# Own DeltaNet states by affine maps made ahead of the recurrence; held rows, outputs and differences moved behind its last step

## The diff under test

For every chunk and head, two matrices of 64x64 are made ahead of the chain (`span_map`): `solved` by `kbg`, and `solved` by `vb`. With them a step of the chain is `SB[n+1] = egl SB[n] + map_b - map_a SB[n]`. PE does one set of four matmuls a step (`step`), with no difference `r` in it. DVE makes `carry = egl SB[n] + map_b` (two operations) and subtracts PE's product (one). Eight maps of 128x512 cover the four tiles (two for each); ScalarE (ACT) copies each out of PSUM (`take_maps`). Four maps are made ahead of C's outputs from its states, four behind the steps 0 to 3. C's products inside the chunks are cut in four pieces behind the steps 4, 5, 7 and 9 and go to `J`. The held rows, the outputs from the states, `r` (four operations of 128x256 where there were sixteen of 32x256) and `delta_within` of all tiles stand behind the last step. The DVE operations between steps stand behind the steps 3, 11 and 14, where they stood behind 2, 4 and 5.

```diff
+            def span_map(i):
+                t, added = divmod(i, 2)
+                if i >= 4:
+                    need(pe, "maps_ready", 4)
+                for n, pair, odd in SPREAD:
+                    if n // PER_TILE == t:
+                        _, c, ps, _ = place(n)
+                        u, to = t * H + 2 * pair + odd, i % 4 * P + pair * D
+                        lhs, rhs = (solved[ps, u, :], vb[ps, t, odd, pair, :]) if added else (kbg[ps, u, :], solved[ps, u, :])
+                        last = mm(T[odd * D:(odd + 1) * D, c, to:to + D], lhs, rhs, start=True, stop=True)
+                done(last, "maps_ps")
+
+            def step(n):
+                t, c, _, _ = place(n)
+                need(pe, "maps_ready", 2 * t + 2)
+                need(pe, "SB_ready", n) if n else None
+                for pair, odd, d in HEADS:
+                    last = mm(K[d, n % 2, pair * D:(pair + 1) * D], maps[2 * t][d, c, pair * D:(pair + 1) * D],
+                              SB[d, n, pair, :], start=True, stop=True)
+                done(last, "step_ps")
+
+            def outputs(t):
+                need(pe, "r_ready", t) if t else need(pe, "maps_ready", 2 * NT)
+                chunks = range(t * PER_TILE, (t + 1) * PER_TILE)
+                by_head(queried, D, lambda d, pair, _, tokens: kvc[d, pair, tokens], lambda d, pair, n, _: SB[d, n, pair, :],
+                        chunks)
+                done(by_head(held, D, lambda d, pair, n, _: kbgT[d, 2 * t + pair, place(n)[2]],
+                             lambda d, pair, n, _: SB[d, n, pair, :], chunks), "held_ps")
...
+            for i in range(4):
+                span_map(i)
             need(pe, "tmp_ready", PRE_LEVELS)
             need(pe, "qg_ready")
             done(by_head(J, D, lambda d, pair, _, tokens: qg[d, pair, tokens], lambda d, pair, n, _: SC[d, n, pair, :]), "oSC_ps")
...
+            WITHIN = {4: range(0, 4), 5: range(4, 8), 7: range(8, 12), 9: range(12, OWN_UNITS)}
             for n in range(OWN_CHUNKS):
-                t, c, ps, _ = place(n)
-                need(pe, "SB_ready", 2 * n) if n else None
-                for pair, odd, d in HEADS:
-                    last = mm(held[ps, odd, pair * D:(pair + 1) * D], kbgT[d, 2 * t + pair, ps], SB[d, n, pair, :],
-                              start=True, stop=True)
-                done(last, "held_ps")
...
+                step(n)
+                if n < 4:
+                    span_map(4 + n)
...
+                if n in WITHIN:
+                    last = c_within(WITHIN[n])
...
+            for t in range(NT):
+                outputs(t)
+                if t:
+                    delta_within(t - 1)
+            done(delta_within(3), "oMB_ps")
...
+            def take_maps(first):
+                need(act, "maps_ps", first + 4)
+                for i in range(4):
+                    done(do(maps[first + i], T[:, :, i * P:(i + 1) * P], ACT.Copy), "maps_ready")
...
                 for pair in range(2):
-                    done(stt(SB[:, n + 1, pair, :], SB[:, n, pair, :], egl[:, 2 * t + pair, c:c + 1], dS[:, pair, :], M, A),
-                         "SB_ready")
+                    done(stt(carry[:, pair, :], SB[:, n, pair, :], egl[:, 2 * t + pair, c:c + 1],
+                             maps[2 * t + 1][:, c, pair * D:(pair + 1) * D], M, A), "carry_ready")
+                need(dve, "carry_ready", 2 * n + 2)
+                need(dve, "step_ps", n + 1)
+                done(tt(SB[:, n + 1, :, :].rearrange("p a d -> p (a d)"), carry[:, :, :].rearrange("p a d -> p (a d)"),
+                        K[:, n % 2, 0:2 * D], SUB), "SB_ready")
```

## The program it belongs to

```python
def step(s, xs):
    q_n, k_n, u_n, w_n, gc_n, qk_n = xs
    v_new = u_n - jnp.einsum('bhcd,bhde->bhce', w_n, s)
    o = (jnp.einsum('bhcd,bhde->bhce', q_n * jnp.exp(gc_n)[..., None], s)
         + jnp.einsum('bhij,bhje->bhie', qk_n, v_new))
    g_last = gc_n[..., -1]
    s = (s * jnp.exp(g_last)[..., None, None]
         + jnp.einsum('bhcd,bhce->bhde', k_n * jnp.exp(g_last[..., None] - gc_n)[..., None], v_new))
    return s, o
```

## Baseline

| | us |
|---|---|
| Median of three runs | 1357.49 (1356.78 to 1361.28) |
| The profiled execution, its own time | 1370.0 |
| Its span on the slowest core, core 4 | 1368.0 |
| The other cores' spans | 1338.6 to 1359.6 |
| The mixers' chain and tail on core 4 | 1098.07 to 1154.26 |

### Its profile

How to read it: one execution, slowest core, us unless ns; L and a number is a source line. 1 busy time by engine, 2 the same in 40 slices (tenths; PEclk the granted TensorE clock), 3 DMA queues, 4 the chain that set the end, 5 groups by cost and what they waited for, 6 DMA issues and landing times. The chain is left out here.

```text
span 1368.0 us, 46091 instructions; the slowest of 8 cores (1338.6 to 1368.0 us)
## 1 busy us (share of the span) xinstructions
PE 1195.4 (87%) x20819; PEld 1038.7 (76%) x20819; DVE 601.1 (44%) x1339; ACT 463.1 (34%) x986; POOL 281.4 (21%) x296
## 2 busy tenths in 40 slices
PE   2699898999999999999999999699876575799976
PEld 2588788889999999999999998577665564556744
DVE  3753554455353453543535310424146343626544
ACT  3634333443334334333343221412163100604522
POOL 0240342141241221312403100010023220200121
PEclk9799999999999999999999999899965555559978
DMA  7611102102113111022020115460000011833541
GB/s 200 167 51 64 34 34 64 34 34 63 49 34 79 34 48 52 31 79 49 33 79 19 60 36 163 131 203 2 4 6 6 4 33 46 276 108 95 178 120 63
DMA packets 76576, 98.05 MB, mean 72 GB/s; under 512 B 12771, under 2 KB 64329, under 8 KB 76246
## 3 DMA queue, kind: packets, MB, share of 16 engines
q1 hardware_dynamic: 72800, 89.72, 22.2%
q0 software_dynamic: 2272, 5.02, 1.0%
q10 hardware_dynamic: 1310, 0.37, 0.1%
HBM read 80.17 MB, written 15.48 MB: 70 GB/s over the span
## 5 line engine op out<-in xcount | busy, mean ns | idle before, releaser
L1660 PE MATMUL p_pj<-p_x_high,p_w_high 128*128 128x256 f32 x672 | 202.3, 301 | 24.9 <-DVE p_w_low L2057 24.4
L1660 PE MATMUL p_pj<-p_w_high,p_x_high 128*128 128x264 f32 (+3 forms) x704 | 220.0, 313 | 1.4 <-DVE p_w_low L2057 1.4
L1660 PE MATMUL p_pj<-p_w_high,p_x_low 128*128 128x264 f32 (+3 forms) x704 | 202.7, 288 | 0.6 <-issue 0.6
L1660 PE MATMUL p_pj<-p_w_low,p_x_high 128*128 128x264 f32 (+3 forms) x704 | 203.2, 289 | 0.1
L1660 PE MATMUL p_pj<-p_x_high,p_w_low 128*128 128x256 f32 x672 | 190.3, 283 | 0.0
L1660 PE MATMUL p_pj<-p_x_low,p_w_high 128*128 128x256 f32 x672 | 190.2, 283 | 0.0
L1660 PEld LDWEIGHTS p_pj<-p_x_high,p_w_high 128*128 128x128 f32 x672 | 128.2, 191 | 28.4 <-issue 24.6
L1660 PEld LDWEIGHTS p_pj<-p_w_high,p_x_high 128*128 128x128 f32 (+1 forms) x704 | 132.0, 188 | 11.1 <-issue 1.5
L1660 PEld LDWEIGHTS p_pj<-p_w_low,p_x_high 128*128 128x128 f32 (+1 forms) x704 | 132.3, 188 | 3.3
L1660 PEld LDWEIGHTS p_pj<-p_w_high,p_x_low 128*128 128x128 f32 (+1 forms) x704 | 132.4, 188 | 3.0 <-issue 0.2
L1660 PEld LDWEIGHTS p_pj<-p_x_low,p_w_high 128*128 128x128 f32 x672 | 128.6, 191 | 0.6
(11 more groups left out here) (641 smaller groups left out, 2393.6 us busy)
## 6 DMA issues: line engine op xcount, KB each, us to landing
p_x_raw<-in_x_fm SPq DMA_DIRECT2D x32, 512.0 KB, 5.4
p_x_rows<-in_x_rows SPq DMA_DIRECT2D x16, 1024.0 KB
work<-in_w_in SPq DMA_DIRECT2D x8, 1024.0 KB, 11.0
work<-in_w_in SPq DMA_DIRECT2D x12, 512.0 KB, 8.4
att_rows<-p_rows SPq DMA_DIRECT2D x20, 256.0 KB, 2.8
wo<-in_w_out SPq DMA_DIRECT2D x6, 512.0 KB, 6.5
c_kT<-att_rows SPq DMA_DIRECT2D x10, 256.0 KB, 4.5
work<-in_x_fm SPq DMA_DIRECT2D x2, 1024.0 KB, 9.9
```

The costliest lines, as they stand in the source:

```text
L1660: last = mm(out, lhs[a], rhs[b], start=start and n == 0, stop=stop and n == 2)
```

## Timing with the edit

The kernel now needs 0.66% less time.

The changed kernel takes 1355.0 us (median of 17 runs, 1348.42 to 1434.11) where the kernel before, timed beside it on the same chip, takes 1361.4. The ratio is 0.9934, 95% interval 0.9912 to 0.9956: 9.0 us less, 6 to 12. The forecast was 11.9 us less, 1345.6 out of 1357.5. The gain is there, about three quarters of the size expected, and inside the range of 1339.5 to 1353 (0.9934 x 1357.5 = 1348.5). The profiled execution took 1356.54 us, and this time core 7 is the slowest.

The account below looks back on a forecast made before the run. It took the step to be bound by two trips between engines and PE's other work, and the stretch ahead by instruction arrival. Last products move from 1146.2 to 1134.3, gaining 11.9: 1357.5 - 11.9 = 1345.6 us, range 1339.5 to 1353.

Parts of the forecast that it names:

- The mechanism: Chain: a step bound by two trips between engines, about 2.4 us, becomes 1.04 us with PE's products and the subtraction.
- The head: Ahead of the chain on core 4: the first step moves from 1098.07 to 1101.9, 3.8 us lost.
- both waits: Head: PE waits for instruction pieces at 1097.46, after 84 passes of maps, and at 1101.02, inside C's outputs.
- The rival of a head without standstills: Head: another phase or prefetched pieces start the first step 2.8 us earlier, at 1099.1; 1342.8 us, chance 0.17.
- The bare step: Chain: PE's path 0.74 plus the subtraction 0.30 gives 1.04 us a step, 15.6 us from step 0 to step 15.
- The subtraction: DVE in each step: 128x128 without a measured row, taken as 0.30 us, between 0.24 and 0.41.
- the rival of the uncovered `carry`: Chain: if PE's work does not cover `carry`, each step costs 0.5 us more, 7.5 in all; 1353.1 us, chance 0.08.
- Work between steps: Behind chain steps: maps lose 0.9 us, C's products 1.8, DVE's operations 2.0; step 15 starts at 1122.2.
- The tail: Behind step 15: three outputs at 1.15 us and four `delta_within` at 1.5; ends 1134.3, where it was 1146.2.
- one of its own signs of being wrong: Tail: the forecast is wrong if pieces of instructions also stop PE there; it reckoned that they allow the tail.
- that rival: Behind the stage: SP holds the last store if POOL or stores take 5 us more; 2.2 us added, 1347.8, chance 0.10.
- the rival of the clock: Stages behind the mixers: a lower granted clock, 1.5 us per 0.01; at 0.66 the kernel takes 1360.6 us; chance 0.07.

Follow-up runs that it names:

- the last kernel: D's gate `gate(2)` moved some 15 us ahead of the chain, against the kernel with held rows and outputs in the chain's last steps: 1351.16 us, ratio to before 0.9829.

## Review

### Why the forecast held, and where it missed

**The mechanism** was the one forecast: a step bound by two trips becomes one with one trip, and two experiments show both halves of it (PE emptied without removing a trip gives 0.5 to 1.1 us; `carry` uncovered costs 5.6). The stage became 12.8 us shorter on the slowest core, 11.9 had been reckoned. That agreement is partly luck, since terms missed to both sides.

**The head.** Expected 3.8 us lost, measured 3.4 on core 7 (3.7 as a mean over the cores). The pieces fell as reckoned: 84 passes of maps, then the rest of them with 84 of C's outputs, then 44. The working had both waits, though it named only the one inside C's outputs as a sign. What differed is their spacing, 3.29 and 3.40 us instead of twice 3.56. The experiment with 128 passes more and the transfers of instructions confirm the reason. The rival of a head without standstills (1342.8 us) is excluded by the two gaps.

**The bare step** is the term that was mis-sized: 1.04 expected, 1.24 measured, 15 x 0.20 = 3.0 us. I had taken the hand-overs of the shape of the held rows. Rows of before and after compare so: from DVE's state to PE's start 0.06 us then and 0.15 now (1120.40 + 0.29 to 1120.84), PE's four matmuls 0.64 and 0.69, from PE's end to DVE's start 0.04 and 0.10 (1120.84 + 0.69 to 1121.63). The tile is 64*64 instead of 64*32. DVE's operations differ too, but other rows speak for the tile: where `carry` follows the 64*64 products, it starts 0.14 us after them, and the first tail operation `r`, a `tensor_tensor` as the subtraction is, hands over to 64*32 products in 0.06 (1123.91 + 0.42 to 1124.39). No run changed the tile alone. The subtraction was right (0.30 and 0.29), and the rival of the uncovered `carry` is not what happened.

**Work between steps.** A map behind a step adds 0.04 us and not 0.3 (once 0.2), because the longer bare step hides it; a quarter of C's products gives 1.63 (1.64 expected, but 0.4 more than the bare step and not 0.6); a DVE operation of 1.22 us adds 0.2 behind step 3 and 0.6 behind step 11, and not 1.0 each. Step 0 to step 15 is 21.26 instead of 20.3: of the 3.0 us lost in the step, 2.0 came back here.

**The tail** is 10.66 instead of 12.1. `delta_within` costs (1.10 - 0.31) / 32 = 0.025 us a pass, not 0.04: 1.03 us a tile, not 1.5. Against that the forecast said that the pieces of instructions allow the tail; they do not, and this was one of its own signs of being wrong. PE stood still for 0.73 and 1.30 us, 2.0 in all. The forecast counted nothing for the level of 2.4 GHz either, and the tail had it from 1128.18 on: the last 53 passes took 1.08 us, where 0.31 + 53 x 0.025 = 1.6 would have been needed at the level before. So the tail came out short by two sizes that helped and in spite of a wait that was denied.

**Behind the stage.** SP was free 1.4 us before its last store, not 2.8, but free, so that rival fails too. The part behind the mixers is 212.4 us as a mean over the cores before and after, at a granted clock of 0.80 and 0.81, so in these two executions the rival of the clock is not seen.

**What is open.** On the mean over eight cores the stretch from C's scores to the first step grew by 3.7 us (3.6 to 7.3) and chain and tail shrank by 15.9, 12.3 us in all, against 9.0 of the ratio, whose interval ends at 12. On the second chip the changed kernel gave back still more (0.9959) with the same chain and tail. The clock goes with it. Over whole runs there, the mean granted clock was 0.904 in the kernel before and 0.903 in the changed one, although a shorter stage at a low clock raises that mean by itself, and 5.8 us arrived of the 11.7 by which the stage is below the 51.9 of the first profile. With C's outputs inside the chain it was 0.909, and 12.4 of 15.5 arrived; in the last kernel it was 0.913 (0.901 in the kernel before beside it), and 19.8 of 20.5 arrived. So over whole runs a loss to the clock is not excluded. The executions differ by some microseconds in when the mixers start and in how fast the pieces come, both ahead of the chain. Whether the change has a part in that, or only the executions, is not settled.

### What to carry to other kernels

A recurrence whose engines hand over twice a step is shortened by removing a hand-over, even for more arithmetic; clearing work from the busy engine hardly helped here. Count the instructions of a stream of small matmuls beside their time: here 128 passes cost 3.6 us ahead of the chain, and 32 at a time cost nothing behind a step, so work that is not needed by the first step belongs into the gaps of the chain. That lasts until the pieces fall behind there too, as they did in the last kernel. Compare two stages with the granted clock beside them: the same program took 31.1 us at 0.60 and 30.1 at 0.64. When an operation of one engine moves, look at what it lets another engine start, and where that runs.

### What the runs showed of the hardware

PE's instructions arrived in pieces of 128 passes, 16,384 bytes each, 3.3 to 3.8 us apart (up to 4.3), and PE stood still at their seams for up to 2.4 us wherever its passes were faster than that. The Trainium skill ("Runtime: NRT & Kernel Launch", section on instruction fetch mechanics) has the blocks of 256 instructions that are fetched; the trace agrees with that, and by its statement that the fill stays hidden the 128 added passes would have cost the 1.9 us of computing, where 3.2 to 4.3 were measured. The trace does not agree with that.

A pair of DVE operations on two inputs in SBUF took 2.34 us instead of 0.48 while an operation of POOL (GpSimd) ran that had started first, kept its 0.48 where DVE had started first, and went back to 0.48 on all cores once POOL's was out of the way. The Trainium skill ("SBUF — State Buffer", section on the two separate sides) says that a DVE operation with two inputs in SBUF and a GpSimd operation that reads SBUF exclude each other: whichever starts first holds the port for its whole instruction, and the other is blocked. By that rule DVE goes on when POOL ends, at 1093.09 + 2.35 = 1095.44, and the pair ended at 1095.71. The trace agrees on the order and on the blocking. The 0.27 us behind POOL's end are those of one operation of the pair and not of two, so the first ended with POOL's operation and not a full operation later.

The same kernels ran their bare steps at two levels of the clock: 1.24 us with PE's products at 0.69 (1.2 GHz) and 0.99 with them at 0.45 (2.4 GHz).
